# A hybrid RG-LRU and sparse-attention layer on eight cores: a gate quarter, the recurrence's input and the order of four queues changed

## The chip, the cores and the metric

One Trainium2 chip, eight cores, all of them running one program on their own data with no exchange between them. The metric is the device time of one execution in microseconds (us), that of the slowest core, as the median over runs; lower is better.

## What is computed

One layer on a sequence of 512 tokens of width 1024, in float32. Cut to what matters here:

```
mod = silu(c) @ w_ada + b_ada; shift, scale, gate = split(mod, 3)
h = rms_norm(x, norm_g) * (1 + scale) + shift
x_lru, z_lru, q, k/v (compressed, selected, window), gate_logits, z_nsa = split(h @ w_in)
xc = causal_depthwise_conv(x_lru, 4 taps) + conv_b
r, i = sigmoid(xc @ w_a + b_a), sigmoid(xc @ w_x + b_x)     # 64 x 64 blocks
a = exp(-8 r softplus(-lam)); u = sqrt(1 - a^2) * (i * xc)
h_lru[t] = a[t] * h_lru[t-1] + u[t]
y = [rms_norm(h_lru) * silu(z_lru), rms_norm(o_nsa) * silu(z_nsa)]
out = x + gate * (y @ w_out)
```

`o_nsa` is the gated sum of three attention branches (compressed, selected, window) of 8 query heads on 2 key heads. With 512 tokens all 8 selected blocks are always taken.

## The kernel before, in words

Each core owns 64 query tokens and gets `x` rotated so that its own tokens are the last 64 of 512 slots; slots ahead of the sequence's first token are masked by `keep` (0 or 1 a slot, made on the core). Tokens lie in four tiles of 128, the model width in `KC` = 8 chunks, the recurrence's 512 channels in `CT` = 4 tiles. There is no scheduler: each engine runs a hand-written queue in order and waits on semaphores, so the order of the work is the order of the lines in `sync_program`, `pool_program`, `act_program`, `dve_program` and `pe_program`. Below, PE is TensorE, DVE VectorE, ACT ScalarE, POOL GpSimd, SP the queue of the loads.

**Start.** ACT squares each token tile of `x` with its row sum (L344) and takes the root (L346). DVE takes the reciprocal (L592) and scales tiles 0 to 2 (L596); ACT scales tile 3 (L377). PE transposes (L904). DVE multiplies rows of `w_ada` with the activated `c` and sums them (`modulate`, L604), and ACT applies shift and scale to a transposed chunk (L360). Table loads of ACT appear as instructions of their own: a dummy activation ahead of need (L339, L387, L444, L447, L492, L497, L506) brings the table in early.

**Projections.** For each chunk PE forms 18 products of 512 columns (L919: `x_lru` and the compressed keys and values, split in a high and a low part). Then come the keys and values of four token tiles (`kv_high` L945 and L946, `kv_low` L953), the recurrence's gates (`gates_of`, L967), the queries (`q_project`, L976) and one half of the output gate z (`z_project(0)`, L987).

**Recurrence.** DVE copies `x_lru` out of PSUM times `keep` (L670) and adds four taps per channel tile (`conv`, L680) onto a tile that ACT has filled with the bias (L374). ACT takes the gates (`rg_act`, L401, L404) and the decays (`decay`, L409 to L412), DVE applies the input gate (L701) and 1 - a^2 (`lru_factor`, L736). One ACT root over all four tiles (L446) follows behind the first attention operands, POOL multiplies (L326), DVE scans (`lru_scan`, L800).

**Attention.** `hidden(0)` (L1000) writes the PSUM bank from which DVE reads the queries to normalise them, so it waits for `qn_ready` (L996, set by L748). `scores(p)` (L1046) gives two score tiles; DVE adds the bias and finds the maximum (`add_bias`, L780), ACT exponentiates (`prob`, L452), DVE scales (`factor`, L787 and L788), PE turns the tile (`turn`, L1058), ACT copies it out (`pt_copy`, L458), PE multiplies with the values (`values`, L1066). The compressed branch runs beside it: DVE's low key part (L825, `kc_ready`), a sum of squares on PE (L1145, `kc_ss`), scores (L1155), softmax (L843 to L859, L505), a transpose (L1164), a copy on ACT (`c_pt`, L508) and the last product (L1169), behind which DVE forms `y` (L863).

**The layer's gate** (1024 columns) has two ways. Columns 0 to 511 go over PE: `gate_partial(0)` and `gate_partial(1)` (L1076), a copy (L485), a sum with `pick` (L1091). Columns 512 to 1023 go over DVE: `gate_rows_of(0)` and `gate_rows_of(1)`, each two sums over 1024 elements (L715), which ACT spreads on diagonals (`gate_diag`, L502) for a product with ones (L1093). `mod_step` counts the sums.

SP's queue holds `zn_w[1]` back until `gate_rows_of(0)` is done, `zl_w[0]` until `q_mm`, `gate_r[1]` and all behind it until `kv_mm` is 4 (L262 to L272).

## Time and profile before

| | us |
|---|---|
| median of 3 runs (lowest, highest) | 134.88 (134.57, 135.01) |
| the profiled execution's own time | 134.42 |
| span of its slowest core, core 5 (all: 130.9 to 132.3) | 132.3 |
| busy on core 5: PE / DVE / ACT / POOL | 116.0 / 111.7 / 86.3 / 9.1 |
| mean granted TensorE clock, by core | 0.993 to 1.000 |
| moved by DMA | 36.06 MB, mean 273 GB/s |

The profile is one execution. The span runs from a core's first to its last instruction; the execution's own time is 2.1 us longer than the longest span. An engine's busy time says little where several engines wait for each other in turn, so the rows below are mostly from the engines' timelines, which list the instructions in order with the idle time ahead of each and what ended it.

### The profile page before, as it was taken

Reading aid. Unit: us, or ns where it says so; the run is one execution under the profiler, and the core shown is the slowest. Engines: PE = TensorE matmul, PEld = TensorE weight load, DVE = VectorE, ACT = ScalarE, POOL = GpSimd, SP = SyncE. Lnnn points to the kernel's source line nnn. Section 1 sums busy time; section 2 is a strip of 40 time slices with the busy share of each in tenths; the row PEclk is TensorE's granted clock in tenths of the full one; section 3 lists DMA queues with packets and bytes.
Section 4 is the critical chain, followed back from the end, with each engine's and each line's share of the span. In section 5 each row is a group of like instructions: output and inputs, shape, how many; then the busy total and the mean of one; then the engine's idle time right before and its main releaser. Section 6 shows DMA issues by size and latency. Waiting matters only on the chain.

```text
span 132.3 us, 2058 instructions; the slowest of 8 cores (130.9 to 132.3 us)
## 1 busy us (share of the span) xinstructions
PE 116.0 (88%) x712; PEld 79.5 (60%) x712; DVE 111.7 (84%) x266; ACT 86.3 (65%) x162; POOL 9.1 (7%) x22
## 2 busy tenths in 40 slices
PE   2802179999999999999999999999999989999980
PEld 1201067878888887888885556566655647672650
DVE  3868599979899895489999999989987999995391
ACT  3298645866667437880113499988897889999400
POOL 6500000000000000000000000000009500000000
PEclk9999999999999999999999999999999999999997
DMA  2999999999999999999999973999999999950003
GB/s 32 193 305 276 352 354 323 332 328 338 332 325 342 344 331 308 335 287 340 374 332 315 381 255 87 320 275 315 297 317 337 339 302 243 336 218 2 0 0 82
DMA packets 7707, 36.06 MB, mean 273 GB/s; under 512 B 1041, under 2 KB 1425, under 8 KB 5394
## 3 DMA queue, kind: packets, MB, share of 16 engines
q1 hardware_dynamic: 7538, 35.81, 84.4%
q10 hardware_dynamic: 160, 0.13, 0.3%
q8 instruction: 5, 0.08, 0.2%
q14 instruction: 4, 0.03, 0.1%
HBM read 35.68 MB, written 0.26 MB: 272 GB/s over the span
## 4 chain that ended last, share of the span: by engine, by line
PE 68%; DVE 10%; DMA 8%; ACT 7%; issue 2%; SPq 2%; DVEq 0%; ACTq 0%
PE ps L919 26%; DMA xt<-x_rows 8%; PE ps L953 6%; PE ps L945 6%; PE ps L946 5%; PE ps L967 3%; PE ps L1066 3%; PE ps L976 3%; PE ps L987 3%; PE ps L1000 3%; PE ps L1101 3%; DVE sc_sb L780 2%; PE ps L904 2%; PE ps L1058 2%; DVE ada_w L604 2%
## 5 line engine op out<-in xcount | busy, mean ns | idle before, releaser
L919 PE MATMUL ps<-h_hl,a_hi 128*128 128x512 f32 x96 | 24.8, 406 | 0.3 <-ACT h_hl L360 0.3
L919 PEld LDWEIGHTS ps<-h_hl,a_hi 128*128 128x128 f32 x96 | 18.6, 196 | 5.0 <-ACT h_hl L360 1.2
L604 DVE CUSTOM_DVE_ANT_0 ada_w<-ada_w,c_b,cols_sb 128x1024 f32<-128x1024 f32 x16 | 20.5, 1280 | 0.6 <-DMA ada_w<-ada 0.4
L904 PE MATMUL ps<-ident,xt 128*128 128x128 f32 x32 | 6.6, 334 | 9.4 <-DVE xt L596 7.1
L352 ACT ACTIVATE a_hi<-a_raw 128x768 fp32r<-128x768 f32 x7 | 5.9, 848 | 11.0 <-DMA a_raw<-w_a 11.0
L919 PE MATMUL ps<-h_hl,a_lo 128*128 128x512 f32 x48 | 12.8, 401 | 0.0
L945 PE MATMUL ps<-kv_hi,h_hl 128*128 128x512 f32 x32 | 12.6, 393 | 0.0
L946 PE MATMUL ps<-kv_hi,h_hl 128*128 128x512 f32 x32 | 12.5, 390 | 0.0
L904 PEld LDWEIGHTS ps<-ident,xt 128*128 128x128 f32 x32 | 4.8, 168 | 12.5 <-issue 6.6
L326 POOL TENSOR_TENSOR lru_c<-lru_c,lru_h 128x512 f32<-128x512 f32 x4 | 5.2, 1326 | 93.4 <-ACT lru_c L446 93.4
L680 DVE SCALAR_TENSOR_TENSOR lru_h<-lru_x,cols_sb,lru_h 128x512 f32<-128x512 f32 x16 | 10.7, 745 | 0.0
L618 DVE TENSOR_TENSOR a_lo<-a_raw,a_hi 128x768 fp32r<-128x768 f32 x8 | 7.7, 958 | 2.4 <-ACT a_hi L352 2.4
L919 PEld LDWEIGHTS ps<-h_hl,a_lo 128*128 128x128 f32 x48 | 8.7, 189 | 1.7
L953 PE MATMUL ps<-kv_lo,h_hl 128*128 128x512 f32 x32 | 8.0, 397 | 0.0
L1101 PE MATMUL ps<-out_w,y 128*64 128x256 f32 (+1 forms) x48 | 7.4, 453 | 0.0
L1000 PE MATMUL ps<-w,cmp_x 128*62 128x256 f32 x64 | 7.3, 381 | 0.0
L953 PEld LDWEIGHTS ps<-kv_lo,h_hl 128*128 128x128 f32 x32 | 5.8, 188 | 2.4 <-issue 1.2
L945 PEld LDWEIGHTS ps<-kv_hi,h_hl 128*128 128x128 f32 x32 | 6.0, 188 | 2.1 <-issue 0.8
L360 ACT ACTIVATE h_hl<-ps,mod,s 128x512 fp32r<-128x512 f32 x7 | 5.4, 775 | 2.5 <-DVE mod L604 2.5
L401 ACT ACTIVATE lru_c<-ps,hb 128x512 f32<-128x512 f32 x4 | 2.7, 685 | 6.3 <-issue 4.1
L946 PEld LDWEIGHTS ps<-kv_hi,h_hl 128*128 128x128 f32 x32 | 6.0, 188 | 1.2
L394 ACT ACTIVATE k_sq<-ps 128x256 f32<-128x256 f32 x4 | 1.5, 385 | 7.5 <-PE ps L953 7.5
(216 smaller groups left out, 237.8 us busy)
## 6 DMA issues: line engine op xcount, KB each, us to landing
ada_w<-ada SPq DMA_DIRECT2D x16, 512.0 KB, 15.1
w<-w SPq DMA_DIRECT2D x2, 2048.0 KB, 32.9
out_w<-w_o SPq DMA_DIRECT2D x4, 1024.0 KB, 19.1
a_raw<-w_a SPq DMA_DIRECT2D x8, 384.0 KB, 15.8
q_w<-w_q SPq DMA_DIRECT2D x2, 1072.0 KB, 26.2
xt<-x_rows SPq DMA_DIRECT2D x4, 512.0 KB, 8.0
kv_raw<-w_kv SPq DMA_DIRECT2D x2, 1024.0 KB, 19.4
zn_w<-w_z SPq DMA_DIRECT2D x2, 1024.0 KB, 16.0
```

The lines of the kernel that those rows point to most:

```text
L352: sc.activation(a_hi[k % A_HL][:], a_raw[k % A_RAW][:], ACT.Copy).then_inc(a_hi_ready, 1)
L360: sc.activation(h_hi[:, k, :], src, ACT.Identity, bias=mod[:, k, 0:1], scale=s1[:, k:k + 1]).then_inc(h_hi_ready, 1)
L604: v.tensor_tensor_reduce(out=r[:, part], in0=r[:, part], in1=c_b[:], scale=0.5, scalar=b_col[:, part, k:k + 1], op0=ALU.mult, op1=ALU.add, ...
L618: v.tensor_tensor(a_lo[k % A_HL][:], a_raw[k % A_RAW][:], a_hi[k % A_HL][:].bitcast(F32), ALU.subtract).then_inc(a_lo_ready, 1)
L680: v.scalar_tensor_tensor(out=lru_h[:, ct, :], in0=lru_x[:, ct, i:i + S], scalar=cols_a[:, ct, R_CW + i:R_CW + i + 1], in1=lru_h[:, ct, :], ...
L904: last = flip(dst[:, t * P:(t + 1) * P], xt[:, t, k * P:(k + 1) * P], ident[:])
L919: return mm(dst, w[k % A_HL][:, m * P:(m + 1) * P], h[:, k, :], start=start, stop=stop)
L945: mm(dst, h_lo[:, k, tok], kv_hi[k // 4][:, k % 4, :], start=(k == 0), stop=False)
L946: mm(dst, h_hi[:, k, tok], kv_hi[k // 4][:, k % 4, :], start=False, stop=False)
L953: last = mm(dst, h_hi[:, k, tok], kv_lo[k // 4][:, k % 4, :], start=False, stop=(k == KC - 1))
L1000: last = mm(ps[w * HD:w * HD + 2 * NCMP, B_HID, 0:HID], cmp_x[w][:, var, j8, KV * var:KV * (var + NCMP)], w1[w][:, j, :], start=(j == 0), ...
L1101: last = mm(ps[e * OWN:(e + 1) * OWN, dst, 0:count], y[:, c0 + ct, :], out_w[(c0 + ct) // 2][:, (c0 + ct) % 2, e * 512 + first:e * 512 + f ...
```

## The change

**The gate.** Columns 256 to 511 leave PE: `gate_partial` is called once, and a third pair of row sums, `gate_row(2, 0)` and `gate_row(2, 1)`, is added on DVE, with two more diagonals on ACT. The sums are now placed one by one in DVE's queue. The third load takes the place of one of the two loads for PE, with the same bytes.

**Start.** ACT squares tile 0 ahead of the activation of `c`, the early table load (L339) is gone, and ACT scales tile 2 as well as tile 3.

**Recurrence.** ACT copies `x_lru` out of PSUM and forms the newest tap with the bias from PSUM (four of each); the four fills with the bias are gone. DVE adds three taps instead of four, and masks only the three columns ahead of each block of 64 slots; the decay at each block's first slot is masked by POOL, which also takes over the scaling of `bias0` and `bias_c`. The gates come earlier on PE, and `q_project` later. ACT's root is split in two, and it and both its table loads stand ahead of the first attention operands. The scans stand ahead of the key parts (0, 1), behind them (2) and between `add_bias(1)` and `factor(0)` (3). `lru_factor(1)` stands ahead of `qn`.

**Tail.** `values(0)` goes behind the sum of squares `kc_ss`. The two new diagonals on ACT stand ahead of `c_pt`.

The diff, cut to its core (the host's slicing of `w_ada`, the same statements at a new place, and small helpers are left out):

```diff
-    gate_r = [sb(f"gate_r{n}", [P, 2, D], at) for n, at in enumerate((r_ada + 8192, r_kv))]
-    gate_in_w = [sb(f"gate_w{n}", [P, KC, 256], r_kv + 8192 * (n + 1)) for n in range(2)]
...
+    gate_r = [sb(f"gate_r{n}", [P, 2, D], at) for n, at in enumerate((r_ada + 8192, r_kv, r_kv + 16384))]
+    gate_in_w = sb("gate_w", [P, KC, 256], r_kv + 8192)
...
+    pt = [sb("pt0", [P, KV, T, 256], r_a + 16384), sb("pt1", [P, KV, T, 256], r_kv + 24576)]
...
-        for n in range(2):
-            sp.dma_start(gate_in_w[n][:].rearrange("p k n -> p (k n)"), gate_w[n]).then_inc(gate_in[n], 16)
+        sp.dma_start(gate_r[2][:].rearrange("p j n -> p (j n)"), gate_rows[2]).then_inc(gate_in[1], 16)
+        sp.dma_start(gate_in_w[:].rearrange("p k n -> p (k n)"), gate_w).then_inc(gate_in[0], 16)
...
+        g.wait_ge(h_lo_ready, KC)
+        for e in range(2):
+            rows = slice(e * HD, e * HD + HD)
+            gp.tensor_scalar(bias0[rows, :], bias0[rows, :], 0.5 ** (e + 1), None, ALU.mult).then_inc(bias_ready, 1)
+            gp.tensor_scalar(bias_c[rows, :], bias_c[rows, :], 0.5 ** (e + 1), None, ALU.mult).then_inc(bias_ready, 1)
...
+        g.wait_ge(a_ready, 3 * CT)
...
+        link(gp.tensor_tensor(later, later, kept.unsqueeze(1).broadcast_to([P, CT, S // OWN - 1]), ALU.mult))
         g.wait_ge(ix_ready, CT)
-        g.wait_ge(sqrt_ready, 1)
         for ct in range(CT):
+            g.wait_ge(sqrt_ready, ct // 2 + 1)
             gp.tensor_tensor(lru_c[:, ct, :], lru_c[:, ct, :], lru_h[:, ct, :], ALU.mult).then_inc(lru_in, 1)
...
+        def x_roots(t0, t1):
+            act.wait_ge(x_ss, t1)
+            sc.activation(root[:, t0:t1], ss_x[:, t0:t1], ACT.Sqrt, scale=1.0 / D, bias=eps[:, 0:1]).then_inc(x_root, t1 - t0)
...
+        def x_scale(t):
+            act.wait_ge(recips, t + 1)
+            sc.activation(xt[:, t, :], xt[:, t, :], ACT.Copy, scale=rs_x[:, t:t + 1]).then_inc(x_ready, 1)
...
+        square(0)
...
+        square(1)
...
-        sc.activation(root[:, 4:5], eps[:], ACT.Sqrt)
...
+        x_roots(0, 2)
+        square(2)
+        x_roots(2, 3)
+        square(3)
+        x_roots(3, 4)
...
-        act.wait_ge(recips, T)
-        sc.activation(xt[:, T - 1, :], xt[:, T - 1, :], ACT.Copy, scale=rs_x[:, T - 1:T]).then_inc(x_ready, 1)
+
+        x_scale(2)
+        x_scale(3)
...
+        def lru_out(ct):
+            act.wait_ge(xl_done, ct + 1)
+            sc.activation(lru_x[:, ct, 3:S + 3], bank(B_X[ct]), ACT.Copy).then_inc(lru_x_ready, 1)
...
+        def newest_tap(ct):
+            act.wait_ge(xl_done, ct + 1)
+            sc.activation(lru_h[:, ct, :], bank(B_X[ct]), ACT.Identity, scale=cols_a[:, ct, R_CW + TAPS - 1:R_CW + TAPS],
+                          bias=cols_a[:, ct, R_CB:R_CB + 1]).then_inc(cb_ready, 1)
+
+        kv_half(0)
+        lru_out(0)
+        lru_out(1)
+        kv_half(1)
+        newest_tap(0)
+        newest_tap(1)
+        lru_out(2)
+        lru_out(3)
+        newest_tap(2)
+        newest_tap(3)
...
         rg_act(0)
+        decay(0)
         rg_act(1)
         tile_out(2)
-        decay(0)
         rg_act(2)
         decay(1)
-
+        rg_act(3)
+        tile_out(3)
+        decay(2)
         act.wait_ge(q_mm, 1)
         sc.activation(q_sqs[:], bank(B_Q)[:, 0:256], ACT.Square).then_inc(q_sqd, 1)
         sc.activation(gates[:].rearrange("p r a -> p (r a)"), bank(B_Q)[:, 256:WQ], ACT.Tanh, scale=0.5).then_inc(g_tanh, 1)
-        tile_out(3)
-        rg_act(3)
-        decay(2)
         decay(3)
...
+        sc.activation(root[:, 5:6], eps[:], ACT.Sqrt)
+        for n in range(2):
+            act.wait_ge(one_less_a2, n + 1)
+            sc.activation(lru_c[:, 2 * n:2 * n + 2], lru_c[:, 2 * n:2 * n + 2], ACT.Sqrt, scale=0.25).then_inc(sqrt_ready, 1)
         z_copy(0)
+        sc.activation(root[:, 6:7], eps[:], ACT.Exp)
         for b in range(2):
...
-        sc.activation(root[:, 5:6], eps[:], ACT.Sqrt)
-        act.wait_ge(one_less_a2, 2)
-        sc.activation(lru_c[:], lru_c[:], ACT.Sqrt, scale=0.25).then_inc(sqrt_ready, 1)
-        sc.activation(root[:, 6:7], eps[:], ACT.Exp)
...
-        act.wait_ge(gp_mm, 2)
-        sc.activation(gate_part[:, 0:512], bank(B_GP), ACT.Copy).then_inc(gp_out, 1)
...
+        act.wait_ge(gp_mm, 1)
+        sc.activation(gate_part[:], bank(B_GP)[:, 0:256], ACT.Copy).then_inc(gp_out, 1)
         pt_copy(4)
         pt_copy(5)
...
         sc.activation(root[:, 7:8], eps[:], ACT.Sqrt)
+        act.wait_ge(mod_step, 2 * KC + 6)
+        for j in range(4, 6):
+            sc.activation(gate_diag[:, j, :], ident[:], ACT.Copy, scale=g_col[:, j:j + 1]).then_inc(gp_out, 1)
         act.wait_ge(ct_mm, 1)
         sc.activation(c_pt[:].rearrange("p k n -> p (k n)"), ps[0:CW, B_CB, :], ACT.Copy).then_inc(cpt_ready, 1)
...
-            dve.wait_ge(x_root, t + 1)
+            dve.wait_ge(x_root, max(t + 1, 2))
             v.reciprocal(rs_x[:, t:t + 1], root[:, t:t + 1]).then_inc(recips, 1)
-            if t == T - 1:
+            if t >= 2:
...
-        normalise(0)
         dve.wait_ge(bias_masked, 4)
         dve.wait_ge(masks_ready, 1)
         link(v.tensor_scalar(bias_tmp[:], keep[:], -1.0, -MASKED, ALU.add, ALU.mult))
-        normalise(1)
         link(v.tensor_tensor(bias0[:], bias0[:], bias_tmp[:], ALU.add))
-        normalise(2)
         link(v.tensor_tensor(bias_c[:], bias_c[:], slot_c[:], ALU.add))
-        normalise(3)
+        for t in range(T):
+            normalise(t)
...
+            dve.wait_ge(lru_x_ready, ct0 + 2)
...
+            kept = keep[:, OWN - 3:S - 3].rearrange("p (b s) -> p b s", s=OWN)[:, :, 0:3]
+            link(v.tensor_tensor(edges, edges, kept.unsqueeze(1).broadcast_to([P, 2, S // OWN - 1, 3]), ALU.mult))
...
+        kv_low_part(0)
+        clear_edges(0)
+        kv_low_part(1)
+        conv(0)
+        clear_edges(2)
+        conv(2)
...
-        conv(0)
-        conv(2)
-        cmp_stack(0)
-        input_gate(0)
-        key_sum(0)
-        key_sum(1)
-        gate_rows_of(0)
-        input_gate(1)
-        key_sum(2)
-        cmp_stack(1)
-        dve.wait_ge(c_ready, 1)
-        v.tensor_copy(c_rep[:], c_silu[:].unsqueeze(2).broadcast_to([P, KC, 32])).then_inc(rep_ready, 1)
-        input_gate(2)
+        def gate_row(n, j):
+
+            dve.wait_ge(gate_in[(2, 3, 1)[n]], 16)
+            v.tensor_tensor_reduce(out=gate_r[n][:, j], in0=gate_r[n][:, j], in1=c_b[:], scale=0.5, scalar=0.0, op0=ALU.mult, op1=ALU.add,
+                                   accum_out=g_col[:, 2 * n + j:2 * n + j + 1]).then_inc(mod_step, 1)
 
...
+        key_sum(0)
+        key_sum(1)
+        dve.wait_ge(c_ready, 1)
+        v.tensor_copy(c_rep[:], c_silu[:].unsqueeze(2).broadcast_to([P, KC, 32])).then_inc(rep_ready, 1)
+        input_gate(0)
+        cmp_stack(0)
+        gate_row(0, 0)
+        input_gate(1)
+        gate_row(0, 1)
+        cmp_stack(1)
+        key_sum(2)
+        input_gate(2)
+        lru_factor(0)
+        input_gate(3)
+        key_sum(3)
         dve.wait_ge(q_sqd, 1)
         v.tensor_reduce(ss_qk[:, 16:20], q_sqs[:].rearrange("p (g d) -> p g d", d=HD), AX.X, ALU.add).then_inc(k_sum, 1)
         dve.wait_ge(g_tanh, 1)
         link(v.tensor_scalar(gates[:], gates[:], 0.5, 0.5, ALU.mult, ALU.add))
-        key_sum(3)
-        dve.wait_ge(k_sum, T + 1)
-        dve.wait_ge(slopes_ready, 9)
-        link(v.scalar_tensor_tensor(out=ss_qk[:], in0=ss_qk[:], scalar=HD * EPS, in1=w_qk[:], op0=ALU.add, op1=ALU.mult))
-        rsqrt(rs_qk[:], ss_qk[:], nt[:])
+        key_scales()
+        lru_factor(1)
         v.tensor_tensor(qn[:].rearrange("p (g d) -> p g d", d=HD), bank(B_Q)[:, 0:256].rearrange("p (g d) -> p g d", d=HD),
...
+        lru_scan(0)
+        lru_scan(1)
         for b in range(2):
...
-        gate_rows_of(1)
+        lru_scan(2)
...
         add_bias(0)
         add_bias(1)
+        lru_scan(3)
         factor(0)
         factor_column(1)
...
-        lru_scan(0)
         factor(2)
...
         add_bias(7)
-        lru_scan(1)
+        gate_row(1, 0)
         factor(6)
...
-        lru_scan(2)
-        lru_scan(3)
         dve.wait_ge(z_ready, 2)
         dve.wait_ge(lru_h_ready, CT)
         v.tensor_tensor(y[:, 0:CT, :], z_t[:, 1, :].rearrange("p (c n) -> p c n", c=CT), lru_h[:, :, S0:S], ALU.mult).then_inc(yl_ready, 1)
+        gate_row(1, 1)
...
-        dve.wait_ge(l_sq, 1)
-        y_sum(0)
+        gate_row(2, 0)
         dve.wait_ge(cs_exp, PAIRS)
         link(v.reciprocal(c_den[:], c_den[:]))
         link(v.tensor_tensor(c_f[:], c_den[:], gates[:, 0, :], ALU.mult))
         link(v.tensor_scalar(c_f[:], c_f[:], valid[:, 0:1], None, ALU.mult))
         v.tensor_tensor(c_s[:], c_s[:], c_f[:].unsqueeze(2).broadcast_to([P, PAIRS, CW]), ALU.mult).then_inc(cp_ready, 1)
-
+        gate_row(2, 1)
+        dve.wait_ge(l_sq, 1)
+        y_sum(0)
 
         dve.wait_ge(o_mm, 1)
...
-                pe.wait_ge(lru_x_ready, CT)
+                pe.wait_ge(cb_ready, CT)
...
         kv_low(0)
         kv_low(1)
-        pe.wait_ge(lru_x_ready, 2)
+        gates_of(0)
         kv_high(2)
-        gates_of(0)
+        gates_of(1)
         kv_low(2)
-        kv_high(3, 0, 2)
-        gates_of(1)
-        kv_high(3, 2, KC)
+        kv_high(3, 0, 3)
         gates_of(2)
+        kv_high(3, 3, KC)
+        gates_of(3)
+        kv_low(3)
         q_project()
-        kv_low(3)
-        gates_of(3)
         z_project(0)
         hidden(0)
...
         def gate_sum(half):
 
-            pe.wait_ge(gp_out, 5)
-            cols_g = slice(half * 256, half * 256 + 256)
-            mm(ps[0:OWN, B_GATE, cols_g], pick[:], gate_part[:, cols_g], start=True, stop=True)
+            pe.wait_ge(gp_out, 5 + 2 * half)
+            first = half * 256
+            if half == 0:
+                mm(ps[0:OWN, B_GATE, 0:256], pick[:], gate_part[:], start=True, stop=True)
             for j in range(2):
-                last = mm(ps[OWN:P, B_GATE, half * 256 + j * P:half * 256 + (j + 1) * P], ones[:, 0:OWN], gate_diag[:, 2 * half + j, :], start=True, stop=True)
+                cols_g = slice(first + j * P, first + (j + 1) * P)
+                if half:
+                    mm(ps[0:OWN, B_GATE, cols_g], ones[:, 0:OWN], gate_diag[:, 4 + j, :], start=True, stop=True)
+                last = mm(ps[OWN:P, B_GATE, cols_g], ones[:, 0:OWN], gate_diag[:, 2 * half + j, :], start=True, stop=True)
             return last
...
-        gate_partial(0)
         turn(2)
...
-        gate_partial(1)
+        gate_partial()
...
         last.then_inc(ck_mm, 1)
         turn(4)
         turn(5)
-        values(0)
         pe.wait_ge(kc_sq, 1)
         pe.wait_ge(kc_ready, 1)
         pe.wait_ge(biased, 8)
@@ -1144,6 +1186,7 @@
             rows = slice(kv * HD, kv * HD + HD)
             last = mm(bank(B_CS[kv])[:, 0:CW], ones[rows, :], kc_m[rows, :], start=True, stop=True)
         last.then_inc(kc_ss, 1)
+        values(0)
         turn(6)
         turn(7)
```

## Rows read from the trace of the kernel before

**Rows 1.** What PE waited for on core 5: us in total, times, longest.

```profile
PE ps L1046 <- DVE negmax L780: 0.5, 1, 0.5
```

**Rows 2.** Timeline of the start: start, length, instruction, idle ahead in brackets.

```profile
7.24 1.28 ACT L339 ACT_TABLE_LOAD   x1
...
13.96 1.06 ACT L344 ACTIVATE sq_out<-xt 128x1024 f32<-128x1024 f32 x1 [1.13 <-DMA xt<-x_rows]
...
15.74 1.15 ACT L377 ACTIVATE xt<-xt,rs_x 128x1024 f32<-128x1024 f32 x1 [0.30 <-DVE rs_x L592]
...
16.94 2.18 PE L904 MATMUL ps<-ident,xt 128*128 128x128 f32 x9 [2.30 <-ACT xt L377]
19.39 2.71 PE L919 MATMUL ps<-h_hl,a_hi 128*128 128x512 f32 x6 [0.26 <-ACT h_hl L360]
```

**Rows 3.** Timelines of DVE and ACT from 54 us.

```profile
62.80 10.69 DVE L680 SCALAR_TENSOR_TENSOR lru_h<-lru_x,cols_sb,lru_h 128x512 f32<-128x512 f32 x16
...
65.18 0.38 ACT L394 ACTIVATE k_sq<-ps 128x256 f32<-128x256 f32 x1 [6.14 <-PE ps L953]
```

**Rows 4.** Timelines of ACT, DVE and PE from 84 to 94 us.

```profile
84.77 0.36 ACT L425 ACTIVATE q_sqs<-ps 128x256 f32<-128x256 f32 x1
...
86.34 0.18 DVE L746 SCALAR_TENSOR_TENSOR ss_qk<-ss_qk,w_qk 128x20 f32<-128x20 f32 x1
...
88.89 0.42 DVE L748 TENSOR_TENSOR qn<-ps,rs_qk 128x256 f32<-128x256 f32 x1
...
91.16 1.22 DVE L736 SCALAR_TENSOR_TENSOR lru_c<-lru_c,lru_x 128x1024 f32<-128x1024 f32 x1
...
86.31 3.67 PE L987 MATMUL ps<-zn_w,h_own 128*64 128x256 f32 x32
89.82 3.62 PE L1000 MATMUL ps<-w,cmp_x 128*62 128x256 f32 x32
```

**Rows 5.** The last line of rows 4 on core 6.

```profile
89.50 3.67 PE L1000 MATMUL ps<-w,cmp_x 128*62 128x256 f32 x32 [0.44 <-DVE qn L748]
```

**Rows 6.** Timelines of PE, DVE, ACT and POOL from 96 to 110 us.

```profile
98.21 0.96 PE L1046 MATMUL ps<-k_st,q_st 64*128 64x512 f32 x6
...
105.67 1.07 PE L1076 MATMUL ps<-gate_w,c_rep 128*32 128x256 f32 x16
...
108.33 0.96 PE L1046 MATMUL ps<-k_st,q_st 64*128 64x512 f32 x6 [0.48 <-DVE negmax L780]
...
102.08 0.99 DVE L796 TENSOR_TENSOR fac<-fac,gates 128x1 f32<-128x1 f32 x1
...
104.56 1.21 DVE L800 TENSOR_TENSOR_SCAN lru_h<-lru_d,lru_c 128x512 f32<-128x512 f32 x1
...
100.35 0.71 ACT L452 ACTIVATE sc_sb<-sc_sb,negmax 128x512 f32<-128x512 f32 x1
...
99.10 5.19 POOL L326 TENSOR_TENSOR lru_c<-lru_c,lru_h 128x512 f32<-128x512 f32 x4 [93.42 <-ACT lru_c L446]
```

**Rows 7.** Timelines of PE and DVE from 112 to 114 us.

```profile
112.97 1.95 PE L1066 MATMUL ps<-pt,v_sb 128*64 128x256 f32 x16
...
113.56 0.24 DVE L825 SCALAR_TENSOR_TENSOR kc_st<-ps,gk,kc_st 128x32 fp32r<-128x32 f32 x1
```

**Rows 8.** Timelines of DVE (a gate sum, the tail), ACT and PE (the tail).

```profile
77.82 1.21 DVE L715 CUSTOM_DVE_ANT_0 gate_r<-gate_r,c_b 128x1024 f32<-128x1024 f32 x1
...
121.42 0.16 DVE L857 TENSOR_TENSOR c_f<-c_den,gates 128x4 f32<-128x4 f32 x1
...
121.89 0.29 DVE L859 TENSOR_TENSOR c_s<-c_s,c_f 128x128 f32<-128x128 f32 x1
...
118.70 1.26 ACT L502 ACTIVATE gate_diag<-ident,g_col 128x128 f32<-128x128 f32 x4
...
122.98 0.59 ACT L508 ACTIVATE c_pt<-ps 32x512 f32<-32x512 f32 x1 [0.29 <-PE ps L1164]
...
122.33 0.61 PE L1164 MATMUL ps<-ident,c_s 128*32 128x128 f32 x4
```

More of the change, by code:

```diff
@@ L335, in act_program, with square @@
         sc.activation(lam_e[:], lam_abs[:], ACT.Exp, scale=-1.0).then_inc(lam_exp, 1)
+        def square(t):
+            act.wait_ge(x_in[t], 16)
+            sc.activation(sq_out[t][:], xt[:, t, :], ACT.Square, accum_out=ss_x[:, t:t + 1]).then_inc(x_ss, 1)
+        def x_roots(t0, t1):
[5 more added lines that the diff above has]
+        square(0)
         act.wait_ge(c_mm, 1)
         sc.activation(c_b[:].rearrange("p (b n) -> p b n", b=2), ps[:, B_C[0]:B_C[0] + 2, :], ACT.Tanh, scale=0.5).then_inc(c_tanh, 1)
+        square(1)
         act.wait_ge(eps_ready, 1)
-        sc.activation(root[:, 4:5], eps[:], ACT.Sqrt)
-        for t in range(T):
-            act.wait_ge(x_in[t], 16)
-            sc.activation(sq_out[t][:], xt[:, t, :], ACT.Square, accum_out=ss_x[:, t:t + 1]).then_inc(x_ss, 1)
-            act.wait_ge(x_ss, t + 1)
-            sc.activation(root[:, t:t + 1], ss_x[:, t:t + 1], ACT.Sqrt, scale=1.0 / D, bias=eps[:, 0:1]).then_inc(x_root, 1)
+        x_roots(0, 2)
[3 more added lines that the diff above has]
+        x_roots(3, 4)
         def a_high(k):
@@ L381, in act_program, with kv_half @@
             h_parts(k)
-        for n in range(2):
+        def kv_half(n):
             act.wait_ge(kv_in[n], 16)
@@ L1240 @@
     g_nsa = np.asarray(g_out_nsa)[:, nsa_rows - LRU]
+    gate_row_cols = 2 * D + np.concatenate([np.arange(512, 1024), np.arange(256, 512)])
     shared = {
```

89 lines of the change are left out of this document (38 added, 51 removed).

## The prediction

> **What bounds the kernel now.** I read the list of what PE waited for first, then the timelines engine by engine, because three engines are over 60% busy and shares don't say who sets the end. Behind its first product PE waits just once, 0.5 us for a maximum from DVE [rows 1]. From the product at 19.39 [rows 2] to the last transposes at 122.33 [rows 8] it works with no other gap. So PE's queue is the path: work taken out of PE is gained only if the next operand is there as much earlier, and every wait put into this queue adds in full. Behind it, ACT and DVE run on short slack: on core 6 the wait for `qn` already costs 0.44 [rows 5]. The tail is a chain through DVE, PE and ACT: `c_s`, transpose, `c_pt`, last product, `y`.
>
> The sum is made on core 5 of the profiled execution, its times being those of before. That execution took 134.42 against a median of 134.88 over the runs, so a difference is added to the median.
>
> **The start.** Only order changes up to the root of tile 3. ACT waits there for the load of that tile (1.13 idle, square at 13.96 [rows 2]). The new order puts the table load of 1.28 [rows 2] into this path: from tile 0's landing three squares, the activation of `c`, the load and two roots make about 6.1, and tile 0 lands at some 7.7, so square 3 could start at 13.8. The idle time hides it; if tile 3 lands early, as on the other cores, up to 0.3 is lost or 0.5 gained. Then ACT scales tile 2 ahead of tile 3. One scaling took 1.15, with some 0.1 of it overlapping the next [rows 2], so tile 3 is ready 1.05 later, less the 0.4 that ACT no longer waits for the reciprocal (tile 2's is there): the nine transposes start 0.66 later, at 17.60. PE's gap of 0.26 behind them [rows 2] absorbs part. First product: **+0.4**, bounds 0 to +0.9 (the roots' order above, and how long products stay slow after the start: 2.71 for the first six here).
>
> **Up to the queries.** PE's work is the same in another order, so what counts is whether operands are there. DVE loses four of 16 adds at 0.67 each (10.69 for 16 [rows 3]) and four copies, so the conv ends about 5 us earlier, at some 68.7; its first half is there at about 64.4, and PE now asks at 67.0. ACT's eight new passes of 0.5 to 0.7 each fall mostly into its 6.14 idle ahead of 65.18 [rows 3]. Hidden, with 2.5 us of cover. The gates then go in turn over PE, ACT, DVE and ACT; the narrowest point is `gates_of(3)`, needed at 79.5 and possible at about 79.3. If that fails it costs what it is late. The third gate load takes the place of another of the same size. SP now holds `zl_w[0]` and all behind it until `q_mm` at 86.4 instead of 83.3, and each of those loads is asked for at least 3 us after its landing. Nothing.
>
> **qn, the first new wait.** `q_project` now ends where `gates_of(3)` did, at 86.4, and only `z_project(0)`, 3.5 from start to start (86.31 to 89.82 [rows 4]), lies between it and `hidden(0)`. In this time ACT must square the queries (0.40 to DVE's start), DVE sum (0.33) and form the gates (0.21), then the key scales (86.34 to 88.89 = 2.55 [rows 4]), then `lru_factor(1)`, which now stands ahead (1.13 from start to start; 1.22 long [rows 4]), and `qn` (0.42 [rows 4]). That is 86.43 + 0.40 + 0.33 + 0.21 + 2.55 + 1.13 + 0.42 = 91.47. `hidden(0)` started at 89.82: **+1.65**, in full, as PE has no gap to swallow it. Before, the chain began three us earlier. `lru_factor(1)` itself is ready (`decay(3)` ends near 88.9).
>
> **Scores.** `scores(0)` moves from 98.21 to 99.86. The root of 1.90 and two table loads, which ran on ACT until 100.35 [rows 6], now lie in the time ahead; but `prob(0)` needed the first maximum, at about 99.9, so only 0.45 of them was on the path, and DVE puts `scan(3)` (1.13 of start to start; 1.21 [rows 6]) into its place: `factor(0)` starts at 99.86 + 1.0 + 1.2 + 1.15 = 103.2 against 101.18. From there DVE loses `scan(0)` (1.13) and the 0.83 by which L796 was long (0.99 [rows 6] against the 0.16 of L857 [rows 8]), and PE loses one partial of 1.07 and the idle 0.48 [rows 6]. By ACT's queue the second `prob(2)` pair, `z_copy`, the tanh and two copies end at 108.2; the turns that wait for these copies end at 108.8. `scores(3)`: 108.8 against 108.33. The running sum on this core falls from 1.65 to **+0.45**; by PE's work alone it could be +0.1.
>
> **kc_ss, the second new wait.** From `scores(3)` PE needs 4.6 to the end of `turn(5)` (108.33 to 112.97 [rows 7]); DVE needs 5.5 to the end of `kc_st` (113.56 + 0.24 [rows 7]), and still does, since `gate_row(1, 0)` takes the place of a scan at the same price (1.21 [rows 8] for 1.21 [rows 6]). Before, `values(0)` (1.95) covered this; now PE stands 0.9 before `kc_ss`. Running sum **+1.35**. ACT gets its `pt_copy(6)` later by the same.
>
> **The tail, the third.** DVE's four scans are gone there, so `yl` and the compressed scores come in time, at about the times of before. ACT reaches its exponentials at 121.1 (119.87 before, +1.2, one of its copies waiting for the turn). `c_s` of L859 follows at 123.1 to 123.4. Then, in the new order, DVE runs `gate_row(2, 1)` (1.21), only behind it ACT forms two diagonals (1.26 for four [rows 8], so 0.6), and only then `c_pt`: 123.38 + 1.24 + 0.6 = 125.2. Without the diagonals `c_pt` would follow the transposes, at 122.98 + 1.4 = 124.4. So **+0.85** more; running sum 125.2 - 122.98 [rows 8] = **+2.2**. `gate_row(2, 0)` lies in DVE's wait for the exponentials and costs nothing; the same number of diagonals and sums of ones on PE, nothing.
>
> Sum: 0.4 + 1.65 - 1.2 + 0.9 + 0.85 = **+2.6**.
>
> **POOL.** The two long scalings of the bias on 64 rows are not in the trace; between nothing and the 1.3 of one multiply (5.19 for four [rows 6]) I take one us each. They fall beside DVE's low parts of the keys. The row of L796 says what that can do: 0.99 instead of 0.16, ending with a POOL multiply [rows 6]. The Trainium skill, GPSIMD Engine Reference, section Specifications, says that GpSimd's SBUF interfaces are shared with VectorE, with contention where a VectorE instruction has two SBUF inputs or runs in a 2-port mode; by that rule the kv low parts, the conv adds and scans 0 and 1, which read two SBUF tensors each, can all be held. I take nothing, for DVE has 2.5 us ahead of the gates and 1.6 ahead of the first scores.
>
> **Rivals.**
> - *One or two of the three waits don't count.* The second or third is swallowed because ACT or DVE run earlier than I have them: 134.88 + 2.6 - 0.9 = 136.6, or without both 135.7. For it: 0.9 and 0.85 are differences of long queues. Against: the DVE order behind `scores(3)` is the old one. 14%.
> - *Faster: PE's queue alone decides.* The partial of 1.07 and the 0.48 go, the start costs 0.4, no operand is late: 134.88 - 1.15 = 133.7. It decides at `qn`: the chain from `q_mm` must take under 3.5 instead of 5.05, and above 4.65 the change can't win. For it: DVE loses over 5 us of work before. Against: that work isn't in this chain. 12%.
> - *DVE held by POOL.* Four bias scalings and four multiplies each hold a two-input DVE op for up to 1.3; past 2.5 us of loss the gates come late, PE waits another 1.0 to 1.5: 134.88 + 2.6 + 1.25 = 138.7. For it: L796. Against: `kv_low` has 2.9 us until PE asks. The rule of the Trainium skill quoted above is this one. 9%.
> - *The gain is spread and the waits are half as long*, ending near no change: 5%.
>
> **The numbers.** Forecast, three waits, 60%: 134.88 + 2.6 = 137.5. Its own range is 136.5 (start 0, scores at +0.1, diagonals 0.6) to 138.4 (start +0.9, gates 0.4 late). To hold 8 in 10 the range goes down through the first rival and leaves out the faster one: 135.2 to 138.8. A measurement of this kernel tells 0.3%, 0.4 us, from no change. Faster 0.12, same 0.05, slower 0.83.
>
> **What would show it.** Right: in PE's waits `hidden(0)` waiting for `qn` by 1.4 to 1.9, the sum of squares behind the key part by 0.7 to 1.1, no wait at `scores(3)` for a maximum but one at the turns; ACT's last diagonals starting just after the sixth gate sum, with `c_pt` behind them. Wrong: `hidden(0)` directly behind `z_project(0)`, or `c_pt` directly behind its transposes. If DVE ops around 54 to 60 us are long where POOL works, the third rival is at work.

## The result and the profile after

The changed kernel takes 137.55 us in the median of 4 runs (137.34 to 138.22); the kernel before took 134.8 beside it. The ratio is 1.0219, 95% interval 1.0181 to 1.0256: slower by 2.75 us. The forecast was 137.5, in the range of 135.2 to 138.8. In some executions two to six cores show a granted clock of 0.84 to 0.94 and the time is 3 to 13% longer; the times, ratios and spans here and below are those of the others, of which a2_values_first has none and a3_cpt_first two.

The clock is no part of it: the granted clock is 0.994 to 1.000 on every core after, as before. Busy time moved as the edit says, on the slowest core (core 4, span 135.5): PE 115.7, DVE 109.4 (111.7 before), ACT 89.6 (86.3), POOL 16.8 (9.1). Less work on the busiest engines and a longer kernel: the time is in PE's waits. The waits of PE on core 4 after the change (us in total, times, longest), without those ahead of the first product:

```profile
PE ps L1044 <- DVE qn L802: 1.9, 1, 1.9
PE ps L1212 <- ACT c_pt L547: 1.1, 1, 1.1
PE ps L1187 <- issue: 0.8, 1, 0.8
PE ps L1101 <- ACT pt L494: 0.5, 1, 0.5
```

Before, there was one line of 0.5 [rows 1]; now four, 4.3 us together, on all eight cores alike. L1187, the sum of squares of the compressed keys, is put down to "issue", but the timeline below shows that it starts 0.1 behind the end of L869.

As PE's queue is the path, I measure it in four stages between starts of PE instructions that both kernels have: first product of `z_project(0)`, `hidden(0)`, `scores(0)`, `scores(3)`, last product of the compressed branch (before: L987, L1000, L1046, L1046, L1169; after: L1031, L1044, L1089, L1089, L1212). Within one kernel they agree over the cores to 0.05, but for the first stage before, which is 3.79 and 4.11 on two cores. Starts from the timelines, core 5 before and core 4 after:

| stage, us | before | after | difference | forecast |
|---|---|---|---|---|
| z to `hidden(0)` | 3.51 | 5.55 | +2.04 | +1.65 |
| `hidden(0)` to `scores(0)` | 8.39 | 8.45 | +0.06 | 0 |
| `scores(0)` to `scores(3)` | 10.12 | 9.05 | -1.07 | -1.2 |
| `scores(3)` to last product | 15.29 | 17.13 | +1.84 | +1.75 |
| sum | 37.31 | 40.18 | +2.87 | +2.2 |

The last stage holds the `kc_ss` and the `c_pt` term. Up to z the forecast had +0.4; b2 and b3 below put it at some 0.1 to 0.3. One term more lies outside all queues: the execution's time is 1.76 to 1.84 longer than its longest span in the four runs after, where it is 2.12 longer in the profiled execution before and 2.09 to 2.20 in 14 more runs of that kernel. So some 0.35 is won outside everything that the traces show, and no run says by what. 2.87 + 0.2 - 0.35 = 2.7, against 2.75 in the medians.

**The first stage.** Timeline of core 4 after (start, length, instruction, idle ahead in brackets):

```profile
86.65 3.62 PE L1031 MATMUL ps<-zn_w,h_own 128*64 128x256 f32 x32
...
86.86 0.39 ACT L465 ACTIVATE q_sqs<-ps 128x256 f32<-128x256 f32 x1
...
87.28 0.42 DVE L797 TENSOR_REDUCE ss_qk<-q_sqs 128x4 f32<-128x256 f32 x1 [2.34 <-ACT q_sqs L465]
...
87.82 0.18 DVE L774 SCALAR_TENSOR_TENSOR ss_qk<-ss_qk,w_qk 128x20 f32<-128x20 f32 x1
...
90.37 1.23 DVE L767 SCALAR_TENSOR_TENSOR lru_c<-lru_c,lru_x 128x1024 f32<-128x1024 f32 x1
...
91.63 0.42 DVE L802 TENSOR_TENSOR qn<-ps,rs_qk 128x256 f32<-128x256 f32 x1
...
92.20 3.67 PE L1044 MATMUL ps<-w,cmp_x 128*62 128x256 f32 x32 [1.93 <-DVE qn L802]
```

Read it against [rows 4]. From ACT's squares to `hidden(0)` it is 5.34 now and was 5.05 before; but before, the squares began 1.54 ahead of `z_project(0)`, and now they begin 0.21 behind its start, so that its 3.5 are all that PE has meanwhile. DVE stands idle for 2.34 ahead of L797: the engine that PE waits for is itself waiting, so DVE's load is not the matter. From L774 to L767 it takes 2.55, as before.

**The scores.** On PE, `scores(0)` at 100.65, and then:

```profile
106.19 1.09 PE L1101 MATMUL ps<-ident,sc_sb 128*128 128x128 f32 x8
...
107.21 0.96 PE L1089 MATMUL ps<-k_st,q_st 64*128 64x512 f32 x6
...
107.92 1.07 ACT L494 ACTIVATE pt<-ps 128x512 f32<-128x512 f32 x2
...
108.65 1.12 PE L1101 MATMUL ps<-ident,sc_sb 128*128 128x128 f32 x8 [0.48 <-ACT pt L494]
...
109.70 0.96 PE L1089 MATMUL ps<-k_st,q_st 64*128 64x512 f32 x6
```

The wait of 0.48 for a maximum [rows 6] is gone and one of 0.48 for ACT's copies stands one step earlier.

**The key part and the tail.** The same core:

```profile
113.32 1.09 PE L1101 MATMUL ps<-ident,sc_sb 128*128 128x128 f32 x8
...
114.85 0.24 DVE L869 SCALAR_TENSOR_TENSOR kc_st<-ps,gk,kc_st 128x32 fp32r<-128x32 f32 x1
...
115.19 0.41 PE L1187 MATMUL ps<-kc_m,ones 64*128 64x32 f32 x4 [0.78 <-issue]
...
115.54 1.95 PE L1109 MATMUL ps<-pt,v_sb 128*64 128x256 f32 x16
...
124.13 0.29 DVE L901 TENSOR_TENSOR c_s<-c_s,c_f 128x128 f32<-128x128 f32 x1
124.34 1.22 DVE L760 CUSTOM_DVE_ANT_0 gate_r<-gate_r,c_b 128x1024 f32<-128x1024 f32 x1
...
124.56 0.61 PE L1207 MATMUL ps<-ident,c_s 128*32 128x128 f32 x4
...
125.60 0.70 ACT L545 ACTIVATE gate_diag<-ident,g_col 128x128 f32<-128x128 f32 x2 [0.66 <-DVE g_col L760]
126.20 0.57 ACT L547 ACTIVATE c_pt<-ps 32x512 f32<-32x512 f32 x1
...
126.83 0.43 PE L1212 MATMUL ps<-c_pt,vc 32*64 32x256 f32 x2 [1.07 <-ACT c_pt L547]
```

`values(0)` (L1109 at 115.54) stood ahead of the sum of squares before [rows 7] and covered DVE; now PE waits 0.78 first. In the tail the transposes start at 124.56, and 1.64 later comes `c_pt`, which came 0.65 later before [rows 8].

### The profile page after: what moved, and what is told of

Read it like the earlier page. It is cut to its first block, busy times and chain, and to the rows that moved or that the text cites. A ratio compares the mean times of both kernels' runs of the same rounds, so it can differ in the third digit from the quotient of the medians.

```text
span 135.5 us, 2034 instructions; the slowest of 8 cores (133.4 to 135.5 us)
## 1 busy us (share of the span) xinstructions
PE 115.7 (85%) x698; PEld 80.1 (59%) x698; DVE 109.4 (81%) x259; ACT 89.6 (66%) x168; POOL 16.8 (12%) x27
## 4 chain that ended last, share of the span: by engine, by line
PE 66%; DVE 10%; ACT 10%; DMA 8%; issue 2%; SPq 1%; DVEq 0%
PE ps L963 26%; DMA xt<-x_rows 8%; PE ps L989 6%; PE ps L997 6%; PE ps L990 5%; PE ps L1044 5%; PE ps L948 3%; PE ps L1011 3%; PE ps L1020 3%; PE ps L1101 2%; ACT xt L357 2%; PE ps L1109 1%; PE ps L1089 1%; ACT pt L494 1%; ACT sc_sb L488 1%
## 5 line engine op out<-in xcount | busy, mean ns | idle before, releaser
L963 PE MATMUL ps<-h_hl,a_lo 128*128 128x512 f32 x48 | 13.3, 415 | 0.0
L326 POOL TENSOR_SCALAR bias<-bias 64x512 f32<-64x512 f32 x2 | 5.1, 2572 | 45.9 <-DVE h_hl L662 45.8
L963 PEld LDWEIGHTS ps<-h_hl,a_lo 128*128 128x128 f32 x48 | 9.2, 200 | 1.9
L1044 PE MATMUL ps<-w,cmp_x 128*62 128x256 f32 x64 | 7.3, 382 | 1.9 <-DVE qn L802 1.9
L488 ACT ACTIVATE sc_sb<-sc_sb,negmax 128x512 f32<-128x512 f32 x8 | 5.7, 719 | 4.3 <-DVE negmax L828 4.3
L726 DVE SCALAR_TENSOR_TENSOR lru_h<-lru_x,cols_sb,lru_h 128x512 f32<-128x512 f32 x12 | 8.1, 746 | 0.0
L989 PEld LDWEIGHTS ps<-kv_hi,h_hl 128*128 128x128 f32 x32 | 6.0, 188 | 2.9 <-issue 1.6
L760 DVE CUSTOM_DVE_ANT_0 gate_r<-gate_r,c_b 128x1024 f32<-128x1024 f32 x6 | 7.3, 1221 | 0.0
L1044 PEld LDWEIGHTS ps<-w,cmp_x 128*62 128x62 f32 x64 | 4.8, 135 | 4.2 <-issue 2.5
L337 POOL TENSOR_TENSOR lru_c<-lru_c,lru_h 128x512 f32<-128x512 f32 x4 | 6.8, 1755 | 2.2 <-ACT lru_c L476 2.2
```

What stands on the lines that cost most here:

```text
L488: sc.activation(sc_sb[u % 4][:], sc_sb[u % 4][:], ACT.Exp, scale=-1.0, bias=negmax[:, u:u + 1], accum_out=den[:, u:u + 1]).then_inc(probs, 1)
L726: v.scalar_tensor_tensor(out=lru_h[:, ct, :], in0=lru_x[:, ct, i:i + S], scalar=cols_a[:, ct, R_CW + i:R_CW + i + 1], in1=lru_h[:, ct, :], ...
L760: v.tensor_tensor_reduce(out=gate_r[n][:, j], in0=gate_r[n][:, j], in1=c_b[:], scale=0.5, scalar=0.0, op0=ALU.mult, op1=ALU.add, accum_out ...
L963: return mm(dst, w[k % A_HL][:, m * P:(m + 1) * P], h[:, k, :], start=start, stop=stop)
L989: mm(dst, h_lo[:, k, tok], kv_hi[k // 4][:, k % 4, :], start=(k == 0), stop=False)
L1044: last = mm(ps[w * HD:w * HD + 2 * NCMP, B_HID, 0:HID], cmp_x[w][:, var, j8, KV * var:KV * (var + NCMP)], w1[w][:, j, :], start=(j == 0), ...
```

## The experiments

Ratios are to the kernel before, timed on the same chip, with 95% intervals. Each kernel's stage lengths are from its profile, in the order of the table above; they tell 0.05 us apart, where a ratio tells some 0.4. "Sum" is that of the four stages (before 37.3, after 40.2).

**a1_qn_first: `qn` ahead of `lru_factor(1)`.**

```diff
-        lru_factor(1)
         v.tensor_tensor(qn[:].rearrange("p (g d) -> p g d", d=HD), bank(B_Q)[:, 0:256].rearrange("p (g d) -> p g d", d=HD),
                         rs_qk[:, 16:20].unsqueeze(2).broadcast_to([P, 4, HD]), ALU.mult).then_inc(qn_ready, 1)
+        lru_factor(1)
```

> The changed kernel with qn ahead of lru_factor(1) on DVE, nothing else. Theory (each wait in PE's queue is paid in full): the wait of hidden(0) for qn falls from 1.93 by lru_factor's 1.26 to 0.7, and 1.1 to 1.3 of the 2.7 us come back (136.3). Rival (DVE and ACT set the pace behind it, and scans 0 and 1 hold the key parts until 99.3): scores(0) then waits for q_st, or the later waits grow, and under 0.5 us comes back.

136.13 us, 1.0154 (1.0121 to 1.0187). Stages 4.29 / 8.62 / 9.04 / 17.13. The first gives back 1.26, what L767 took from start to start, and 0.67 of the wait stays: that part is the chain of squares, sums and root itself, on queries that end 3 us later than before. The second stage is 0.17 longer: on core 4 DVE's low part of the queries (L815) ends at 98.35 and `scores(0)` starts at 98.50, so what delays DVE here, two scans beside POOL's products, now counts; c1 moves one of them away.

**a2_values_first: `values(0)` back ahead of the sum of squares.**

```diff
         last.then_inc(kc_ss, 1)
-        values(0)
...
         turn(5)
+        values(0)
         pe.wait_ge(kc_sq, 1)
```

> The changed kernel with values(0) back ahead of kc_ss. Theory: PE no longer stands 0.78 us ahead of kc_ss, turn(6) comes 1.1 earlier, pt_copy(6) and the whole tail with it, and 0.8 to 1.1 us come back (136.6). Rival: ACT's queue (two table loads between these copies) is the bound there, the wait moves to another place, and less than 0.3 comes back.

This kernel has no time that can be used. On cores 0, 1 and 4 to 7 of its profile the stages are 5.55 / 8.45 / 9.04 / 16.25: 0.88 less in the last, nothing elsewhere. The same kernel, **c4_values_again**:

> The same kernel as a2_values_first: the changed kernel with values(0) ahead of the key part's sum of squares, as it was before. Its stages gave 0.88 us less than the changed kernel in the last part and nothing elsewhere: 1.015 of the kernel before, 136.6 to 136.7. If that was a matter of the one execution, the stage from scores(3) to the last product is not 16.25 again.

136.34 us, 1.0125 (1.0082 to 1.0169), and again 5.55 / 8.45 / 9.04 / 16.25. Sum 39.3, 0.9 under the changed kernel; the medians, of two sets, lie 1.2 apart.

**a3_cpt_first: `c_pt` ahead of the two new diagonals.**

```diff
-        act.wait_ge(mod_step, 2 * KC + 6)
-        for j in range(4, 6):
-            sc.activation(gate_diag[:, j, :], ident[:], ACT.Copy, scale=g_col[:, j:j + 1]).then_inc(gp_out, 1)
         act.wait_ge(ct_mm, 1)
         sc.activation(c_pt[:].rearrange("p k n -> p (k n)"), ps[0:CW, B_CB, :], ACT.Copy).then_inc(cpt_ready, 1)
+        act.wait_ge(mod_step, 2 * KC + 6)
+        for j in range(4, 6):
+            sc.activation(gate_diag[:, j, :], ident[:], ACT.Copy, scale=g_col[:, j:j + 1]).then_inc(gp_out, 1)
```

> The changed kernel with the two new diagonals behind c_pt on ACT. Theory: c_pt follows its transposes at once, PE's wait of 1.07 for it goes, and 0.9 to 1.0 us come back (136.6), since the diagonals then lie beside the last product. Rival: the gate's sum on PE now waits for the diagonals behind c_pt, g_bc comes as late as before, and under 0.4 comes back.

136.12 us, 1.0146 (1.0101 to 1.019), from two runs. Stages (cores 0 to 3, 6 and 7) 5.55 / 8.45 / 9.04 / 16.14: 0.99 less in the last. That the diagonals go behind `c_pt` costs nothing: from the last product to the end of the span it is 8.7 us, as in the changed kernel and before.

**a4_three: all three.**

> All three edits together. Theory, if the three add up: 1.2 + 0.95 + 0.95 = 3.1 us come back, 134.4, level with the kernel before or just below. Rival (one slack serves several): less than 2.3 us, above 135.2.

134.46 us, 1.0027 (0.9996 to 1.0059). Stages 4.29 / 8.62 / 9.04 / 15.30, sum 37.25, that of before. The three orders are the whole loss in the stages, and they add up: 1.26 + 0.88 + 0.99 = 3.13, less the 0.17 of the second stage, against 2.93 between the sums. The tail of a4_three on core 4 (timeline):

```profile
121.27 1.22 DVE L760 CUSTOM_DVE_ANT_0 gate_r<-gate_r,c_b 128x1024 f32<-128x1024 f32 x1
...
121.51 0.61 PE L1207 MATMUL ps<-ident,c_s 128*32 128x128 f32 x4
...
122.16 0.59 ACT L544 ACTIVATE c_pt<-ps 32x512 f32<-32x512 f32 x1 [0.29 <-PE ps L1207]
...
122.65 0.68 ACT L547 ACTIVATE gate_diag<-ident,g_col 128x128 f32<-128x128 f32 x2
```

`c_pt` is 0.65 behind the transposes again, and DVE's gate sum of 1.22 beside it is free. The mean span of the eight cores, 131.78 over ten runs, is still 0.37 above the 131.41 of the kernel before beside it: that lies ahead of the stages, where the start is. The ratio hides it, because the 0.35 outside the spans is won here too (1.80 against 2.15).

Is the rest of the change worth anything? The next four, timed together, ask that; the first three stand on a4_three.

**b1_start: a4_three with the start of before** (order of squares and roots, the early table load, DVE scaling tile 2).

> a4_three with the start of the kernel before: early table load, squares and roots tile by tile, tile 2 scaled on DVE. Theory: ACT's second scaling and nothing else made the first product late (median over cores 18.8 against 18.2 us); 0.4 to 0.6 us come back, 133.9. Rival (the load of tile 3 and the rise of PE's speed set the start): the first product moves, but the products of chunk 0 stay slow as much longer, and under 0.2 comes back.

134.79 us, 0.9953 (0.993 to 0.9976); stages 4.29 / 8.61 / 9.04 / 15.30, those of a4_three. The two were not timed together: beside a4_three the kernel before took 134.15, here 135.54, so ratios of different sets are not read against each other.

**b2_order: a4_three with the queries first.**

```diff
         gates_of(3)
-        kv_low(3)
         q_project()
+        kv_low(3)
...
-        key_sum(3)
         dve.wait_ge(q_sqd, 1)
...
+        key_sum(3)
         key_scales()
```

On ACT, the squares of the queries also go ahead of `tile_out(3)`.

> a4_three with q_project ahead of kv_low(3) on PE, and the squares, sums and tile_out(3) of ACT and DVE in the order of before; decay(2) ahead of q_mm. Theory: from q_mm to hidden(0) PE now has 5.5 us of work instead of 3.5, the chain to qn then hangs on the key squares of tile 3, and the wait of 0.7 falls to 0.2 to 0.3: 0.4 to 0.5 us come back, 134.0. Rival: the key parts on DVE, held by the scans and POOL, are then the bound of scores(0), and nothing comes back.

135.25 us, 0.9983 (0.9961 to 1.0005). Stages 4.17 / 8.82 / 9.04 / 15.30: 0.12 won at `qn` (a wait of 0.49 stays, 0.2 to 0.3 was expected), 0.20 lost at once, because a wait for DVE's low part of the queries comes up that was not there:

```profile
91.80 6.84 POOL L337 TENSOR_TENSOR lru_c<-lru_c,lru_h 128x512 f32<-128x512 f32 x4 [2.17 <-ACT lru_c L476]
...
93.13 4.43 DVE L779 TENSOR_TENSOR_SCAN lru_h<-lru_d,lru_c 128x512 f32<-128x512 f32 x2 [0.32 <-POOL lru_c L337]
...
98.79 0.41 DVE L815 TENSOR_TENSOR q_st<-ps,q_st 128x256 fp32r<-128x256 f32 x1
...
99.34 0.96 PE L1089 MATMUL ps<-k_st,q_st 64*128 64x512 f32 x6 [0.32 <-DVE q_st L815]
```

Two scans take 4.43 here; one scan alone takes 1.21 [rows 6].

**b3_both: b1 and b2 together.**

> b1 and b2 together. Theory: 0.9 to 1.0 us below a4_three, 133.4, faster than the kernel before by 0.7 to 1.0%. Rival: level with the kernel before.

135.0 us, 0.9964 (0.9942 to 0.9986); stages 4.17 / 8.81 / 9.04 / 15.30. Nothing over b1; the 133.4 did not come, as the gain at `qn` did not either.

**The start** can't be read from one profile: the same kernel's cores differ by 1.5 us at the first product. Over all cores of six profiles with the new start (those of a2 and a3 aside) the median first product starts at 18.89, with the old start (six profiles) at 18.36: 0.5 later, as forecast. How much of it reaches the end is told by the spans, averaged over the eight cores of each run. b2 and b3 differ in the start alone and have the same stages; their mean spans are 132.50 (11 runs) and 132.19 (12 runs), so the new start costs 0.31, give or take 0.17 (95%). The four kernels of the last set (c1 and c2 with the old start, c3 and c4 with the new) give, less their stages, 0.12, give or take 0.15. So a part of the 0.5 reaches the end, and the rest is made up on the way to z.

**b4_gate_only: the kernel before, with the gate quarter alone moved to DVE** (the two row sums stand in DVE's waits in the tail, the diagonals behind `c_pt`, the third load as in the change).

> The kernel before with the gate quarter alone moved: gate_partial(0) off PE, the two row sums in DVE's waits of the tail, the diagonals behind c_pt. Theory: PE's 1.07 us are not on the path there, since scores(3) waits for DVE's maximum (0.48 idle before): PE's wait grows to about 1.5 and the time stays within 0.2 us of before. Rival (PE's queue alone decides): 1.0 us faster, 133.8.

135.06 us, 0.9977 (0.9956 to 0.9999). Stages 3.5 / 8.4 / 10.11 / 15.29, to 0.01 those of before: PE lost a partial of 1.07 between `scores(0)` and `scores(3)`, and the stage did not shorten. (On five cores the first stage is longer, 3.71 to 4.29, as on two cores of the kernel before.) The mean span is that of before, 132.30 against 132.34. The wait did not come where it was expected, at the maximum (0.49, as before), but at the turns. Timeline of core 4:

```profile
98.58 0.96 PE L1054 MATMUL ps<-k_st,q_st 64*128 64x512 f32 x6
...
100.72 0.71 ACT L452 ACTIVATE sc_sb<-sc_sb,negmax 128x512 f32<-128x512 f32 x1
...
102.45 0.99 DVE L802 TENSOR_TENSOR fac<-fac,gates 128x1 f32<-128x1 f32 x1
...
106.35 1.07 ACT L458 ACTIVATE pt<-ps 128x512 f32<-128x512 f32 x2
...
107.08 1.12 PE L1066 MATMUL ps<-ident,sc_sb 128*128 128x128 f32 x8 [0.97 <-ACT pt L458]
```

The work of 1.07 became a wait of 0.97. So PE's queue was not the only path there: behind the partial ran the chain score, exponential, factor, copy, just as long. In a4_three the same removal shortens the stage by 1.07. What made the difference, DVE's scan at another place, or ACT's root moved ahead?

**c3_scan_old_place: a4_three with scan 3 where the kernel before had scan 0.**

```diff
         add_bias(1)
-        lru_scan(3)
         factor(0)
...
         dve.wait_ge(gl_sq, 1)
         v.scalar_tensor_tensor(out=gl_q[:], in0=gl_q[:], scalar=1.0, in1=bank(B_HID)[:, 0:HID], op0=ALU.add, op1=ALU.mult).then_inc(gl_poly, 1)
+        lru_scan(3)
         factor(2)
```

> a4_three (start as in the changed kernel) with scan 3 in the place where the kernel before had its scan 0, between the gelu and factor(2); ACT's roots and table loads stay ahead, and the gate partial stays out. It tells why taking the partial's 1.07 out of PE alone brought nothing between scores(0) and scores(3) in b4_gate_only (10.11), but 1.07 in the changed kernel (9.04). If DVE's scan in that place is what held the maxima, the stage goes back to 9.8 to 10.1 and the time to about 1 us above a4_three. If it was ACT's root of 1.9 and its table loads behind the first scores, the stage stays at 9.0 and the time at that of a4_three.

134.81 us, 0.9998 (0.9954 to 1.0042). Stages 4.30 / 8.61 / 9.12 / 15.29: the scan's place is worth 0.08. Timeline of its core 4:

```profile
98.18 0.96 PE L1089 MATMUL ps<-k_st,q_st 64*128 64x512 f32 x6
...
99.91 0.72 ACT L488 ACTIVATE sc_sb<-sc_sb,negmax 128x512 f32<-128x512 f32 x1 [4.52 <-DVE negmax L828]
...
101.67 0.16 DVE L844 TENSOR_TENSOR fac<-fac,gates 128x1 f32<-128x1 f32 x1
...
104.73 1.07 ACT L494 ACTIVATE pt<-ps 128x512 f32<-128x512 f32 x2
```

Line by line against b4: from `scores(0)` to the first exponential 1.73 instead of 2.14, as the root and its tables no longer delay ACT (0.41); L844 takes 0.16, where L802 took 0.99 beside a POOL product (0.83); the first copies come 6.55 behind `scores(0)` instead of 7.77. 0.41 + 0.83 is this 1.22. The two came together with the early root, and no run moves the root alone: that the early root is what opened this is read from these lines, not shown by an experiment of its own. What is shown is that the scan's place is not it.

**c1_scan1_later: b3_both with scan 1 behind the low part of the queries.**

```diff
         lru_scan(0)
-        lru_scan(1)
...
                         ALU.subtract).then_inc(q_ready, 1)
+        lru_scan(1)
         lru_scan(2)
```

> b3_both with scan 1 moved from ahead of the low parts of the stacked keys to behind the low part of the queries, so that only scan 0 stands between DVE's normalised keys and the operands of scores(0). Theory 1: the contention with POOL's products makes scan 1 cost over two us ahead of k_st and q_st, and PE waits for q_st; then hidden(0) to scores(0) falls from 8.81 to 8.4, PE's 0.3 wait for q_st goes, and the time is 0.4 us under b3_both (134.6, 0.993 of the kernel before). Theory 2: PE's transposes and ACT's high parts set scores(0), DVE has slack: the stage stays within 0.1 of 8.8 and the time is that of b3_both.

134.09 us, 0.9949 (0.9916 to 0.9982). Stages 4.17 / 8.45 / 9.04 / 15.30: 0.36 less in the second, theory 1. Timeline of its core 4:

```profile
90.82 5.90 POOL L337 TENSOR_TENSOR lru_c<-lru_c,lru_h 128x512 f32<-128x512 f32 x4 [2.16 <-ACT lru_c L472]
...
92.13 2.27 DVE L777 TENSOR_TENSOR_SCAN lru_h<-lru_d,lru_c 128x512 f32<-128x512 f32 x1 [0.28 <-POOL lru_c L337]
...
96.21 2.71 DVE L777 TENSOR_TENSOR_SCAN lru_h<-lru_d,lru_c 128x512 f32<-128x512 f32 x2
```

One scan beside POOL takes 2.27; scans 1 and 2, later, 2.71 for both. This kernel and b1 are the best of all, each 0.5% under the kernel before, with intervals that end at 0.9982 and 0.9976. But of these 0.7 us the stages hold 0.35 (c1) and 0.07 (b1), and 0.35 is what all kernels built on the changed one win outside the spans.

**c2_scan3_later: c1 with scan 3 behind the sixth biased score.**

> c1_scan1_later with scan 3 moved as well, from between the first two biased scores and factor(0) to behind the sixth. Theory 1: scan 3 delays factor(0), and with it the third biased score and ACT's first copies, by about 0.7; without it PE's wait for ACT's copies at the second turns (0.5) goes and scores(0) to scores(3) falls from 9.04 to about 8.6: 0.4 us under c1, and the best of all. Theory 2: ACT's own queue (three copies and exponentials of 0.7 to 1.1 each) sets those turns: the stage stays at 9.0. Theory 3: the scan behind the sixth score delays factor(4), and the wait turns up at the next turns: 9.0 to 9.5.

134.28 us, 0.9982 (0.9945 to 1.0018). Stages 4.17 / 8.45 / 8.93 / 15.83. The wait for ACT's copies is gone, as theory 1 has it, but the gain is 0.11: PE now waits at `scores(3)` for the maximum:

```profile
105.17 0.69 DVE L826 CUSTOM_DVE_ANT_0 sc_sb<-ps,bias 128x512 f32<-128x512 f32 x1 [0.70 <-PE ps L1087]
...
106.53 0.98 PE L1087 MATMUL ps<-k_st,q_st 64*128 64x512 f32 x6 [0.39 <-DVE negmax L826]
```

DVE had been idle for 0.70 until the scores came, so this wait is the loop from one pair of scores to the next itself. And 0.53 is lost in the last stage, not at the turns of theory 3: `turn(4)` comes only 0.12 later behind `scores(3)` than in c1, and the rest is lost at the compressed scores and `values(1)`, where PE waits for ACT.

## Why the forecast held, and where its terms were off

- **PE's queue as the path: held** for added waits, with one limit. Each wait put into it cost its full length (a1, a2, c4, a3), and the three undone bring its stages back to those of before (a4). Work taken out of it was another matter: b4 shows the removal of 1.07 alone brings nothing.
- **The start, +0.4: right in kind, too large.** The first product is 0.5 late as worked out, but the forecast took a late first product as a late end, and of the 0.5 only 0.31 (b2 against b3) or 0.12 (the last set) arrives there. Where the rest is made up stays open.
- **qn, +1.65: right in place, undersized; 2.04.** From z to the sum's start 0.63 instead of 0.52; `lru_factor(1)` 1.26 from start to start instead of 1.13; and 0.15 from the end of `qn` to PE, for which the sum had no term. `hidden(0)` before had that reaction hidden.
- **Scores, -1.2: measured -1.07.** The forecast had one partial, L796 and `scan(0)` go, and ACT's queue setting the end at the turns. So it came: the wait is for ACT's copies. The forecast had 0.45 for the root and 0.83 for L796; the lines of b4 and c3 give 0.41 and 0.83, and c3 shows that the scan's place is worth 0.08. That the early root brought both is argued.
- **kc_ss, +0.9: 0.88. The diagonals, +0.85: 0.99.** Both by the mechanisms named; the second by `gate_row(2, 1)`, which ended at 125.56, and 0.60 of diagonals.
- **Hidden work: held.** The conv ended at 68.7, as forecast (two halves on DVE from 60.47 and from 64.67, 4.06 and 4.07 long), `gates_of(3)` started at 79.93 without a wait, and no load is waited for.
- **Outside the spans, nothing: -0.35 measured.** The sum had no such term, and its cause stays open.
- **The total, +2.6: 2.75 measured, and the closeness is in part luck.** The stages took 2.87 where the forecast had 2.2, and `qn` is 0.4 of that; the start took 0.1 to 0.3 where it had 0.4. The spans so grew by 3.1 (134.66 in the mean of all cores and runs, 131.56 in the profiled execution before), and the 0.35 outside them brought the time back to the forecast.

The signs named ahead came but for a size: `hidden(0)` waits for `qn` by 1.93 (1.4 to 1.9 was said), the sum of squares by 0.78, the wait for a maximum is gone and one at the turns is there, and the last diagonals start at 125.60, just behind the sixth gate sum.

Of the rivals: "PE's queue alone decides" would need the `qn` chain under 3.5; it took 5.55. "One or two waits don't count" is refuted by a2, c4 and a3 apart. "DVE held by POOL" named a real hold, at the wrong place: it costs nothing in the changed kernel, as PE stands behind `qn` anyway and the second stage is 8.45 against 8.39, but 0.17 as soon as `qn` is early (a1), and 0.36 with the queries first (b2, b3 against c1). Where it was looked for, at DVE's low parts of the keys, at most 0.4 was lost: 2.29 to 2.69 over the eight cores of the changed kernel, where one takes 2.29 alone.

## What to carry to other kernels

When an instruction is put ahead of another in a queue, ask who waits for the other one, not whether the first is needed soon: `lru_factor(1)` and two diagonals were each harmless in cost and each stood ahead of the one operand that the busiest engine asked for next. `values(0)` is the same seen from the other side: on the busiest engine it was work that covered a wait, and it was put behind that wait. A shorter queue on the busiest engine gains nothing while a second chain of the same length runs beside it; find that chain (here score, exponential, factor, copy) before moving work for its sake. And measure in stages between instructions that both kernels share: they gave 0.05 us where the times of the runs gave 0.4. What lies outside the stages needs its own measure, here the mean span over all cores and the time less the longest span; without them a gain of 0.35 would have been put down to the queues.
